# A two-block fp32 kernel on one core: projections of the unnormalised, scaled residual behind two norms, and other places for the delta rule's inverse

## The chip, the cores and the metric

The chip is a Trainium2; the program runs on one core of it. The metric is the device time of one execution in microseconds (us), lower is better. TensorE (PE) multiplies, VectorE (DVE) and ScalarE (ACT) work on tiles and read TensorE's results in PSUM, GpSimd (POOL) works on tiles in SBUF, SyncE (SP) issues most of the loads.

## What is computed

Two model blocks on x of 512 tokens by 1024 features, all in fp32. The first block is a hybrid layer (gated delta rule beside dilated attention), the second a layer with adaptive scale and shift, two attentions and a gated FFN.

```python
h = rms_norm(x, norm_w); proj = h @ w_in            # block 1
y_dn = deltanet_branch(...)     # inverse of (I + A) per chunk, then a scan over chunks
x = x + concat([y_dn, y_att]) @ w_out
h = _rmsnorm(x, norm1_g) * (1.0 + scale1) + shift1  # block 2, first norm
proj = h @ w_in_2               # its first 512 columns: the queries of the window attention
x = x + gate1 * (merged @ w_out_2)
h2 = _rmsnorm(x, norm2_g) * (1.0 + scale2) + shift2 # second norm
u = h2 @ w_up; a, g = split(u); a = conv3(a)        # causal, per feature, + conv_b
x = x + gate2 * ((gelu(a) * g) @ w_down)
```

For a column block W of a projection, `(x * r * s + shift) @ W` is `r * ((x * s) @ W) + shift @ W`, where r is one number per token (the reciprocal root mean square) and s one per feature.

## The kernel before

Activations lie transposed (feature on the partition, 512 tokens along it), eight tiles `xT[:, kt]` of 128 features. Each fp32 product is made of three fp32r ones: weights are split into `whi` (ScalarE, `hi(n)`, line 1153) and `wlo` (GpSimd, `lo(n)`, line 438), activations into `h_hi` (`hh`) and `h_lo` (`hl`), and `three` (line 639) issues hi·hi, hi·lo and lo·hi. Weights come in numbered blocks n of 1024 by 256, with two buffers each of `raw`, `whi` and `wlo`; a block gives two output tiles T of 24 matmuls each. `hi(n)` waits until both tiles of block n-2 are done, `lo(n)` waits for `hi(n)`, and the load of n+2 waits for both. Every engine runs its own instructions strictly in the order in which they are written, and semaphores tie them.

- Preparation of the delta rule. `gate_steps(norm_steps, w)` (lines 589 and 680) spreads tiles 29 to 32 (the attention gate, blocks 15 and 16) over eight `head_sum`s (842), four steps of three matmuls to each. ScalarE takes each head sum through `rsqrt` (three activations) and, after the fourth, does `hi(N_S1)` for block 17; VectorE finishes each. Then a loop over four chunks c: TensorE makes products, transposes and two broadcasts (859), ScalarE exponentials, `kbe`, `ktail`, `vb`, VectorE the chain of lines 1765 to 1787 that ends in `X[:, c]`. `X`, `XT`, `AT`, `P1` lie over `h_hi` and `h_lo`, so the gate tiles must be done before.
- Inverse in six levels (906 on), `kbe` and `vb` products, the scan over four chunks. ScalarE and GpSimd split the attention half into `hh[:, 4:8]`, `hl[:, 4:8]` behind the inverse; each chunk's delta half is multiplied, split and subtracted (VectorE 1839, POOL 501, ACT 1376, POOL 503).
- Output projection (blocks 17 to 20, tiles 33 to 40): tiles 33 and 34 start with the attention half (kt 4 to 7) and then wait for the last `h_lo`. VectorE adds each tile to `xT` (1846), ScalarE squares it (1176), and TensorE sums the squares with `norm_sum` (677), two after each block but the first and four at the end.
- First norm: `rsqrt`, `newton`, then per kt: VectorE `nhf` (1570), ScalarE bias and `h_hi` (1393, 1396), VectorE `h_lo` (1502). Block 21 (tiles 41, 42, queries) starts with the first `h_lo`, kt by kt; block 22 follows, then 23. On ScalarE `hi(22)` stands ahead of the eight `h_hi`, `hi(23)` behind the evacuation of tiles 41 and 42.
- Second norm: the same, after the projection of tiles 91 to 98. Block 46 gives tiles 99 and 100 (both halves of the first up tile), block 47 tiles 101 and 102; `hi(48)` stands behind the Gelu of tile 99.

## Time and profile before

| | |
|---|---|
| median of 3 runs | 1252.33 us (1248.83 to 1252.34) |
| the profiled execution, its own time | 1250.68 us |
| its span on the profile | 1248.9 us |
| TensorE busy | 1154.6 us, 92% |
| VectorE, ScalarE, GpSimd busy | 609.1, 501.9, 495.1 us |
| mean granted TensorE clock | 0.971 of full |

The page gives the shares and the chain of work that ended last; idle time of an engine that is off this chain costs nothing. In the timelines a matmul's own duration overlaps the next one's, so the pace of matmuls is read from start to start. The span is 1.8 us shorter than the execution's own time.

### The profile page before, as it was taken

Reading aid. Unit: us, or ns where it says so; the run is one execution under the profiler, and the core shown is the slowest. Engines: PE = TensorE matmul, PEld = TensorE weight load, DVE = VectorE, ACT = ScalarE, POOL = GpSimd, SP = SyncE. Lnnn points to the kernel's source line nnn. Section 1 sums busy time; section 2 is a strip of 40 time slices with the busy share of each in tenths; the row PEclk is TensorE's granted clock in tenths of the full one; section 3 lists DMA queues with packets and bytes.
Section 4 is the critical chain, followed back from the end, with each engine's and each line's share of the span. In section 5 each row is a group of like instructions: output and inputs, shape, how many; then the busy total and the mean of one; then the engine's idle time right before and its main releaser. Section 6 shows DMA issues by size and latency. Waiting matters only on the chain.

```text
span 1248.9 us, 15616 instructions
## 1 busy us (share of the span) xinstructions
PE 1154.6 (92%) x5616; PEld 912.3 (73%) x5616; DVE 609.1 (49%) x1191; ACT 501.9 (40%) x826; POOL 495.1 (40%) x387
## 2 busy tenths in 40 slices
PE   6998999996798797999999998997999999989997
PEld 5775777674697575777777766875888888878886
DVE  4376887546673425356666666425433334320003
ACT  5446444365343326344434455425433233311124
POOL 4443332344322352433333232443444555534443
PEclk9998999989899898999999997998999999999999
DMA  8576465510120032334441221342233333322221
GB/s 170 135 158 133 124 135 129 142 34 1 49 88 1 15 117 85 99 121 135 137 129 56 68 68 34 102 135 84 68 101 101 91 85 93 101 101 69 99 67 68
DMA packets 114286, 116.32 MB, mean 93 GB/s; under 512 B 4817, under 2 KB 97191, under 8 KB 114228
## 3 DMA queue, kind: packets, MB, share of 16 engines
q1 hardware_dynamic: 98800, 86.58, 25.6%
q10 hardware_dynamic: 14212, 26.13, 6.6%
q0 software_dynamic: 1216, 2.83, 0.7%
q8 instruction: 36, 0.59, 0.2%
q14 instruction: 22, 0.18, 0.0%
HBM read 113.41 MB, written 2.12 MB: 93 GB/s over the span
## 4 chain that ended last, share of the span: by engine, by line
PE 85%; DVE 6%; ACT 4%; issue 1%; DMA 1%; POOL 1%; SPq 0%; ACTq 0%; DVEq 0%
PE bank L642 23%; PE bank L643 22%; PE bank L644 22%; PE bank L792 3%; PE bank L817 2%; PE bank L800 2%; PE bank L913 2%; PE bank L924 2%; DMA raw<-w_in 1%; PE bank L677 1%; PE bank L721 1%; PE bank L937 1%; DVE nhf L1570 1%; DVE h_lo L1502 1%; ACT whi L1158 1%
## 5 line engine op out<-in xcount | busy, mean ns | idle before, releaser
L448 POOL TENSOR_TENSOR wlo<-raw,whi 128x512 fp32r<-128x512 f32 x312 | 421.5, 1381 | 606.9 <-ACT whi L1158 606.8
L642 PE MATMUL bank<-h_hi,whi 128*128 128x512 f32 x1016 | 417.0, 410 | 26.1 <-DVE h_lo L1502 17.6
L643 PE MATMUL bank<-h_lo,whi 128*128 128x512 f32 x1016 | 400.8, 394 | 0.0
L644 PE MATMUL bank<-h_hi,wlo 128*128 128x512 f32 x1016 | 400.1, 394 | 0.0
L642 PEld LDWEIGHTS bank<-h_hi,whi 128*128 128x128 f32 x1016 | 194.0, 191 | 92.0 <-issue 37.0
L644 PEld LDWEIGHTS bank<-h_hi,wlo 128*128 128x128 f32 x1016 | 193.4, 190 | 42.4
L643 PEld LDWEIGHTS bank<-h_lo,whi 128*128 128x128 f32 x1016 | 194.0, 191 | 40.1 <-issue 3.4
L1158 ACT ACTIVATE whi<-raw 128x2048 fp32r<-128x2048 f32 (+1 forms) x79 | 150.2, 1901 | 174.4 <-PE bank L644 159.6
L1279 ACT ACTIVATE pT_a<-bank 128x256 f32<-128x256 f32 (+3 forms) x80 | 32.4, 405 | 195.1 <-PE bank L800 195.1
L642 PE MATMUL bank<-ffn_hi,whi 128*128 (+1 forms) x176 | 70.3, 399 | 4.1 <-DVE ffn_lo L1502 4.1
L1599 DVE SCALAR_TENSOR_TENSOR ada_acc<-ada_w,small,ada_acc 128x512 f32<-128x512 f32 x84 | 71.2, 848 | 0.0
L643 PE MATMUL bank<-ffn_lo,whi 128*128 (+1 forms) x176 | 70.0, 398 | 0.0
L644 PE MATMUL bank<-ffn_hi,wlo 128*128 (+1 forms) x176 | 70.0, 398 | 0.0
L1952 DVE SCALAR_TENSOR_TENSOR x_res<-bank,modc,x_res 128x512 f32<-128x512 f32 x8 | 6.0, 751 | 119.8 <-PE bank L644 119.8
L1472 ACT ACTIVATE fg<-fc 128x512 f32<-128x512 f32 x22 | 13.9, 632 | 110.9 <-DVE fc L1942 110.9
L1265 ACT ACTIVATE s_a<-s_a,small 128x256 f32<-128x256 f32 (+3 forms) x96 | 50.6, 528 | 2.0 <-DVE small L1678 2.0
L1502 DVE TENSOR_TENSOR ffn_lo<-ff,ffn_hi 128x512 f32 x22 | 27.2, 1238 | 39.9 <-ACT ffn_hi L1475 39.9
L1675 DVE CUSTOM_DVE_ANT_0 s_a<-bank,abase 128x256 f32<-128x256 f32 (+3 forms) x64 | 28.1, 439 | 37.3 <-PE bank L792 36.5
L1698 DVE TENSOR_SCALAR p_a<-s_a,small 128x256 f32<-128x256 f32 (+3 forms) x80 | 44.8, 560 | 2.8
L1946 DVE TENSOR_TENSOR ff<-bank,fg 128x512 f32<-128x512 f32 x22 | 15.2, 692 | 57.4 <-PE bank L644 56.7
L642 PEld LDWEIGHTS bank<-ffn_hi,whi 128*128 128x128 f32 x176 | 33.4, 190 | 12.5 <-issue 4.5
L643 PEld LDWEIGHTS bank<-ffn_lo,whi 128*128 128x128 f32 x176 | 33.5, 190 | 8.1
(310 smaller groups left out, 1483.7 us busy)
## 6 DMA issues: line engine op xcount, KB each, us to landing
raw<-w_in SPq DMA_DIRECT2D x66, 512.0 KB, 5.6
ada_w<-w_ada ACTq DMA_DIRECT2D x96, 256.0 KB, 2.9
raw<-w_up SPq DMA_DIRECT2D x44, 512.0 KB, 4.6
raw<-w_down SPq DMA_DIRECT2D x22, 512.0 KB, 4.0
raw<-w_out SPq DMA_DIRECT2D x16, 512.0 KB, 4.5
...
```

Of the source, the lines that this page charges most:

```text
L448: ins = pool.tensor_tensor(wlo[s][:, c], raw[s][:, c], whi[s][:, c].bitcast(F32), ALU.subtract)
L642: pe.matmul(ps, wh, h_hi, start=start, stop=False)
L643: pe.matmul(ps, wh, h_lo, start=False, stop=False)
L644: return pe.matmul(ps, wl, h_hi, start=False, stop=stop)
L792: pe.matmul(bank[QK[g % 2]][:, 0:mp["k"].shape[-1]], mp["q"], mp["k"], start=True, stop=True)\
L1158: act.activation(used(whi[s], n), used(raw[s], n), ACT.Copy).then_inc(S["hi_ready"], 1)
L1265: act.activation(s_[g % (2 * M)][:, 0:n], s_[g % (2 * M)][:, 0:n], ACT.Exp, bias=stat[:, 1:2], scale=maps[g]["slope"], accum_out=stat[:, 2 ...
L1279: act.activation(pT_[w % 2][:, 0:n], bank[TB[w % 2]][:, 0:n], ACT.Copy).then_inc(S["att_pT"], 1)
L1502: return dve.tensor_tensor(dst, src, high.bitcast(F32), ALU.subtract).then_inc(S[done], 1)
L1599: ins = dve.scalar_tensor_tensor(ada_acc[:, :], ada_w[p % 4][:, :], csil[:, kt:kt + 1], ada_acc[:, :], op0=ALU.mult, op1=ALU.add)
L1675: link(dve.tensor_tensor_reduce(out=s_[g % (2 * M)][:, 0:n], in0=bank[QK[g % 2]][:, 0:n], in1=mp["bias"], scale=1.0, scalar=-3e38, op0=ALU ...
L1698: ins = dve.tensor_scalar(p, s, stat[:, 3:4], None, ALU.mult)
```

## The change

1. Inverse. `X` and `XT` lie in place of v and k (`qkv` tiles 8 to 11 and 4 to 7), `AT` and `P1` over the attention's keys and values. `h_hi` and `h_lo` stay whole during the preparation, so tiles 31 and 32 move into it: `norm_steps` gives two steps to each head sum and 3, 3, 3, 3, 4 steps after them (tile 30 in bank 7, tiles 31 and 32 in bank 3). Tile 31 ends with the second step of chunk 1, and that chunk's third step opens tile 32 in the same bank, after VectorE has emptied it. GpSimd makes the diagonals of chunks 0 and 1 ahead of the squares. `grow` and `brow` are the two broadcasts, apart. `hi(N_S1)` keeps its place behind the fourth `rsqrt`.
2. Scan and output projection. The attention half is split before the last products of the inverse; scan outputs use banks 6, 5, 4, 7; three tiles (33 to 35) start with the attention half; VectorE does the last chunk's gate product and `h_lo`.
3. Both norms. ScalarE writes `raw_h = xT * s` beside each square, VectorE `raw_l`; squares are added on VectorE for kt 0 to 5, so three `norm_sum`s stand where eight stood. `raw_gemm` multiplies blocks 21 and 46 by the scaled residual while the norm is still being made; VectorE builds `shift @ W` from 8 operations on 256 columns (`weight_shift`), and applies r and the shift to the finished tiles (`raw_queries`, `raw_ups`) behind `h_lo` of kt 4. Blocks 22 and 47 now are the ones paced by `h_lo`. `h_hi` takes one activation instead of two. Loads of blocks 23 and 48 wait for `weight_shift`.

```diff
-X = at("dn_X", [P, TT, DN_H, P], offset=split_at)[0]
-XT = at("dn_XT", [P, TT, DN_H, P], offset=split_at + 8192)[0]
-AT = at("dn_AT", [P, TT, DN_H, P], offset=split_at + 24576)[0]
-P1 = at("dn_P1", [P, TT, DN_H, P], offset=split_at + 16384)[0]
+X, XT = (qkv[:, f:f + 4, :].rearrange("p h (c i) -> p c h i", c=TT) for f in (8, 4))
+AT = at("dn_AT", [P, TT, DN_H, P], offset=U + 49152)[0]
+P1 = at("dn_P1", [P, TT, DN_H, P], offset=U + 57344)[0]
...
+raw_h, raw_l = (at(f"raw_h{k}", [P, KT, SEQ], F32R, offset=U + 49152 + 16384 * k)[0] for k in range(2))
...
+    for s in range(2):
+        weights(N_S2 + s, cols(w_in2, 256 * s))
+    sp.wait_ge(S["w_shift"], 1)
+    with sp.Fori(1, 8) as i:
...
+    pool.wait_ge(S["dn_ktr"], 2 * c + 1)
...
+    def diagonals(c):
+        pool.tensor_tensor(P1[:, c % 2], over(gdec[:, 4 * c:4 * c + 4]), each(m(C_TRIU)), ALU.mult).then_inc(S["dn_gtri"], 1)
+        pool.tensor_tensor(P1[:, 2 + c % 2], over(beta[:, 4 * c:4 * c + 4]), each(ident), ALU.mult).then_inc(S["dn_gtri"], 1)
+    pool.wait_ge(S["att_pv"], 32)
+    pool.wait_ge(S["g_ready"], 1)
+    pool.wait_ge(S["in_masks"], 16)
+    diagonals(0)
+    diagonals(1)
...
-    pool.wait_ge(S["tile_ready"], T_S1)
...
+    for c in (2, 3):
+        pool.wait_ge(S["dn_grow"], c - 1)
+        pool.wait_ge(S["dn_brow"], c - 1)
+        diagonals(c)
+        start_xt(pool, c - 2)
+    start_xt(pool, 2)
+    start_xt(pool, 3)
...
+SCAN_OUT = (6, 5, 4, 7)
 def gate_bank(T):
-    return bank[T % 2]
+    return bank[{30: 7, 31: 3, 32: 3}.get(T, T % 2)]
 FILL_N, FILL_T = N_S2 + 3, T_S2 + 6
 dil_steps = lambda w: min(8 + 4 * (w + 1), 128)
-norm_steps = lambda w: 128 + 4 * (w + 1)
+norm_steps = lambda w: 130 + 2 * w if w < 8 else 144 + 3 * (w - 7) + w // 12
...
+    def norm_sum(tag, part):
+        if part == 0:
+            pe.wait_ge(S["n_acc"], before(tag, "acc") + 5)
+        else:
+            pe.wait_ge(S["rms_sq"], before(tag, "sq") + 6 + part)
+        mm = pe.matmul(bank[2][:, :], m(C_INVD), (nacc, nsq[0], nsq[1])[part][:, :], start=part == 0, stop=part == 2)
+        if part == 2:
+            mm.then_inc(S["rms_sum"], 1)
+    def raw_gemm(tag, n, T):
+        pe.wait_ge(S["lo_ready"], n + 1)
+        norm_sum(tag, 0)
+        norm_sum(tag, 1)
+        for u in range(2):
+            bank_free(T + u)
+        for kt in range(KT):
+            pe.wait_ge(S["raw_lo"], before(tag, "sq") + kt + 1)
+            for u in range(2):
+                mm = three(ring(T + u)[:, :], n % 2, kt * 256 + u * P, raw_h[:, kt, :], raw_l[:, kt, :],
+                           kt == 0, kt == KT - 1)
+                if kt == KT - 1:
+                    mm.then_inc(S["tile_ready"], 1)
+            if kt == 0:
+                norm_sum(tag, 2)
+        pe.wait_ge(S["w_shift"], before(tag, "c") + 1)
+        for u in range(2):
+            pe.matmul(bank[7][:, 64 + u:65 + u], wshift[:, u * P:(u + 1) * P], m(C_ONE)[:, 0:1], start=True, stop=True)
...
-                evac(pe, T - 2)
+                evac(pe, T - 2 if T != 32 else 31)
+                if T == 30:
+                    pe.wait_ge(S["mod_add"], ADA_DN // 8)
...
+    def grow(c):
+        pe.wait_ge(S["dn_gtri"], 2 * c + 1)
+        if c < 2:
+            evac(pe, 28 + c)
+        else:
+            pe.wait_ge(S["dn_exp"], c - 1)
+        pe.matmul(bank[c % 2][:, :], m(C_ONE), P1[:, c % 2].rearrange("p h i -> p (h i)"), start=True, stop=True)\
+            .then_inc(S["dn_grow"], 1)
+    def brow(c):
+        pe.wait_ge(S["dn_gtri"], 2 * c + 2)
+        if c == 0:
+            pe.wait_ge(S["nt_done"], 13)
+        else:
+            pe.wait_ge(S["dn_dtb"], c)
+        pe.matmul(bank[2][:, :], m(C_STRIL), P1[:, 2 + c % 2].rearrange("p h i -> p (h i)"),
+                  start=True, stop=True).then_inc(S["dn_brow"], 1)
     for w in range(8):
         gate_steps(norm_steps, w)
+        if w == 4:
+            grow(0)
...
+    brow(0)
+    pe.wait_ge(S["nt_done"], 14)
+    gate_steps(norm_steps, 8)
...
-            broadcasts(c + 1)
+            grow(c + 1)
+        gate_steps(norm_steps, 9 + c)
+        if c + 1 < TT:
+            brow(c + 1)
...
+    first = [(T_S1 + k, N_S1 + k // 2, k % 2) for k in range(3)]
+    pe.wait_ge(S["att_lo"], 4)
+    for half in (1, 0):
+        if half == 0:
+            pe.wait_ge(S["dn_lo"], 3)
+            pe.wait_ge(S["dn_lo_last"], 1)
+        for T, n, u in first:
+            if half:
+                pe.wait_ge(S["lo_ready"], n + 1)
+                bank_free(T)
+            for kt in range(4 * half, 4 * half + 4):
+                mm = three(ring(T)[:, :], n % 2, kt * 256 + u * P, hh[:, kt, :], hl[:, kt, :], kt == 4, kt == 3)
+            if half == 0:
+                mm.then_inc(S["tile_ready"], 1)
+    gemm(N_S1 + 1, T_S1 + 3, (1,))
+    for j in range(2, 4):
+        gemm(N_S1 + j, T_S1 + 2 * j)
+    raw_gemm("n1", N_S2, T_S2)
     fold(ADA_S1 // 8)
-    for j in range(1, 3):
-        gemm(N_S2 + j, T_S2 + 2 * j)
+    gemm(N_S2 + 1, T_S2 + 2, ready=(S["rms_lo"], before("n1", "lo") + 1))
+    gemm(N_S2 + 2, T_S2 + 4)
...
+    raw_gemm("n2", N_S5, T_S5)
     fold(ADA_S4 // 8)
-    gemm(N_S5, T_S5, ready=(S["rms_lo"], before("n2", "lo") + 1))
-    gemm(N_S5 + 1, T_S5 + 2)
+    gemm(N_S5 + 1, T_S5 + 2, ready=(S["rms_lo"], before("n2", "lo") + 1))
...
+    def residual(tag, kt, g):
+        if kt >= 3:
+            act.wait_ge(S["n_acc"], before(tag, "acc") + kt - 2)
+        act.activation(nsq[kt % 2][:, :] if kt else nacc[:, :], xT[:, kt, :], ACT.Square).then_inc(S["rms_sq"], 1)
+        act.activation(raw_h[:, kt, :], xT[:, kt, :], ACT.Copy, scale=g[:, kt:kt + 1]).then_inc(S["raw_hi"], 1)
...
+    for p in range(4):
+        act.wait_ge(S["att_mix"], p + 1)
+        act.activation(hh[:, 4 + p, :], qk_att[:, p, :], ACT.Copy).then_inc(S["att_hi"], 1)
...
-        act.wait_ge(S["rms_sum"], before(tag, "sum") + KT)
+        act.wait_ge(S["rms_sum"], before(tag, "sum") + 1)
         rsqrt(bank[2][:, :], nry[0][:, :], nry[1][:, :], "rms_rs")
         hi(n)
         for kt in range(KT):
             act.wait_ge(S["rms_hf"], before(tag, "hf") + kt + 1)
-            act.activation(nhf[kt % 2][:, :], nhf[kt % 2][:, :], ACT.Identity,
-                           bias=modc[:, shift + kt:shift + kt + 1]).then_inc(S["rms_aff"], 1)
-            act.wait_ge(S["rms_aff"], before(tag, "aff") + kt + 1)
-            act.activation(hh[:, kt, :], nhf[kt % 2][:, :], ACT.Copy).then_inc(S["rms_hi"], 1)
+            act.activation(hh[:, kt, :], nhf[kt % 2][:, :], ACT.Identity,
+                           bias=modc[:, shift + kt:shift + kt + 1]).then_inc(S["rms_hi"], 1)
...
-            if j < 2:
+            if j == 0:
+                evac(act, T)
+                act.activation(q_a2[:, t, :], q_a2[:, t, :], ACT.Identity, bias=c_col[:, t:t + 1]).then_inc(S["q2_ready"], 1)
+            elif j == 1:
...
+    def up_tile(s, i, first):
+        T = T_S5 + 2 * s
+        if first:
+            act.wait_ge(S["f_conv"], 1)
+        else:
+            evac(act, T, i)
+        act.activation(fg[s][:, :], fc[s][:, :], ACT.Gelu).then_inc(S["f_gelu"], 1)
+        hi(N_S5 + s + 2, i)
...
+    def residual_lo(tag, kt, g):
+        if 1 <= kt <= 5:
+            dve.wait_ge(S["rms_sq"], before(tag, "sq") + kt + 1)
+            if kt >= 2:
+                dve.wait_ge(S["n_acc"], before(tag, "acc") + kt - 1)
+            dve.tensor_tensor(nacc[:, :], nacc[:, :], nsq[kt % 2][:, :], ALU.add).then_inc(S["n_acc"], 1)
+        dve.wait_ge(S["raw_hi"], before(tag, "sq") + kt + 1)
+        dve.scalar_tensor_tensor(raw_l[:, kt, :], xT[:, kt, :], g[:, kt:kt + 1], raw_h[:, kt, :].bitcast(F32),
+                                 op0=ALU.mult, op1=ALU.subtract).then_inc(S["raw_lo"], 1)
+    def weight_shift(n, shift):
+        dve.wait_ge(S[f"raw_full{n % 2}"], 32 * (n // 2 + 1))
+        link(dve.tensor_scalar(wshift[:, :], raw[n % 2][:, 0:256], modc[:, shift:shift + 1], None, ALU.mult))
+        for kt in range(1, KT):
+            ins = dve.scalar_tensor_tensor(wshift[:, :], raw[n % 2][:, 256 * kt:256 * kt + 256], modc[:, shift + kt:shift + kt + 1],
+                                           wshift[:, :], op0=ALU.mult, op1=ALU.add)
+            if kt < KT - 1:
+                link(ins)
+        ins.then_inc(S["w_shift"], 1)
...
-                rest(hl[:, kt - 1, :], buf[(kt - 1) % 2][:, :], hh[:, kt - 1, :], "rms_lo")
+                dve.scalar_tensor_tensor(hl[:, kt - 1, :], nhf[(kt - 1) % 2][:, :], modc[:, shift + kt - 1:shift + kt],
+                                         hh[:, kt - 1, :].bitcast(F32), op0=ALU.add, op1=ALU.subtract).then_inc(S["rms_lo"], 1)
+            if kt == 5:
+                raw_tiles()
...
-    dve.wait_ge(S["tile_ready"], 33)
...
+        gate_tiles(norm_steps, 9 + c)
...
+            if e == TT - 1:
+                mx4, tok = four(mixf[e % 2][:, :]), slice(e * P, (e + 1) * P)
+                dve.wait_ge(S["dn_scaled"], e + 1)
+                dve.tensor_tensor(mx4, mx4, zs[:, 0:4, tok], ALU.mult).then_inc(S["dn_mix_last"], 1)
+                dve.wait_ge(S["dn_hi"], e + 1)
+                rest(hl[:, 0:4, tok], mx4, hh[:, 0:4, tok], "dn_lo_last")
...
+            if kt >= 1:
+                residual_lo("n1", kt - 1, g1c)
+            if kt == 6:
+                weight_shift(N_S2, 0)
+    residual_lo("n1", 7, g1c)
...
+    def raw_queries():
+        dve.wait_ge(S["ada_fold"], ADA_S1 // 8 + 1)
+        link(dve.tensor_tensor(c_col, bank[7][:, 64:66], q_scale, ALU.mult))
+        for t in range(2):
+            T = T_S2 + t
+            dve.wait_ge(S["tile_ready"], T + 1)
+            dve.scalar_tensor_tensor(q_a2[:, t, :], ring(T)[:, :], q_scale[:, t:t + 1], nry[1][:, :], op0=ALU.mult, op1=ALU.mult)\
+                .then_inc(S[f"evac{T % 4}"], 1)
+    norm_h("n1", g1c, 0, raw_queries)
...
+    def raw_ups():
+        dve.wait_ge(S["ada_fold"], ADA_S4 // 8 + 1)
+        link(dve.tensor_copy(c_col, bank[7][:, 64:66]))
+        for g in range(2):
+            T = T_S5 + g
+            dve.wait_ge(S["tile_ready"], T + 1)
+            dve.tensor_tensor(mA[g][:, :], ring(T)[:, :], nry[1][:, :], ALU.mult).then_inc(S[f"evac{T % 4}"], 1)
+            evac(dve, T)
+        link(dve.tensor_scalar(mA[0][:, :], mA[0][:, :], c_col[:, 0:1], None, ALU.add))
+    norm_h("n2", g2c, 24, raw_ups)
```

## Rows read from the trace of the kernel before

**Rows 1.** The page: share of the span of the chain that ended last, by engine

```profile
PE 85%; DVE 6%; ACT 4%; issue 1%; DMA 1%; POOL 1%; SPq 0%; ACTq 0%; DVEq 0%
```

**Rows 2.** The view of stretches: busy us (instructions) of each engine, granted clock, DMA

```profile
core 0: us, PE busy (x) PEld busy (x) DVE busy (x) ACT busy (x) POOL busy (x), PEclk, DMA share, GB/s
283.00:326.50 43.50, 24.79 (x132) 17.25 (x130) 31.18 (x46) 25.66 (x82) 21.55 (x17) 0.92 0.00 1
...
475.50:491.00 15.50, 7.27 (x25) 4.99 (x25) 13.08 (x14) 11.16 (x15) 6.59 (x4) 0.78 0.24 78
```

**Rows 3.** Timeline, preparation: start us, us, engine, line, tile, [idle before it, releaser]

```profile
274.85 1.90 ACT L1158 ACTIVATE whi<-raw 128x2048 fp32r<-128x2048 f32 x1
276.65 0.67 ACT L1184 ACTIVATE dn_ryy<-bank,small 128x512 f32<-128x512 f32 x1
...
291.20 0.15 DVE L1770 TENSOR_TENSOR small<-bank,small 128x4 f32<-128x4 f32 x1
...
301.60 0.15 DVE L1770 TENSOR_TENSOR small<-bank,small 128x4 f32<-128x4 f32 x1
...
325.86 0.73 DVE L1787 TENSOR_TENSOR dn_X<-dn_X,mats 128x512 f32<-128x512 f32 x1
...
307.40 0.63 PE L903 MATMUL bank<-mats,dn_AT 128*128 128x128 f32 x4 [3.23 <-ACT dn_vb L1334]
```

**Rows 4.** Timeline, VectorE, end of the scan

```profile
423.73 0.75 DVE L1839 SCALAR_TENSOR_TENSOR mixf<-bank,small,dn_ktail 128x512 f32<-128x512 f32 x1
```

**Rows 5.** Timeline, TensorE, end of the scan and output projection

```profile
428.43 0.80 PE L642 MATMUL bank<-h_hi,whi 128*128 128x512 f32 x1 [5.48 <-POOL h_lo L503]
...
431.58 0.48 PE L643 MATMUL bank<-h_lo,whi 128*128 128x512 f32 x1
...
442.37 0.39 PE L642 MATMUL bank<-h_hi,whi 128*128 128x512 f32 x1
...
446.45 1.88 PE L677 MATMUL bank<-nsq,mats 128*128 128x512 f32 x4
```

**Rows 6.** The chain in order of time: start us, us, what

```profile
446.62 1.72 PE bank L677 x4
```

**Rows 7.** Timeline, first norm: TensorE, then VectorE, ScalarE and GpSimd

```profile
471.75 3.78 PE L677 MATMUL bank<-nsq,mats 128*128 128x512 f32 x8
483.37 0.76 PE L642 MATMUL bank<-h_hi,whi 128*128 128x512 f32 x1 [7.84 <-DVE h_lo L1502]
...
477.61 0.75 DVE L1506 SCALAR_TENSOR_TENSOR nry<-bank,small,nry 128x512 f32<-128x512 f32 x1 [4.31 <-ACT nry L1186]
...
479.12 2.43 DVE L1570 SCALAR_TENSOR_TENSOR nhf<-x_res,small,nry 128x512 f32<-128x512 f32 x2
481.47 1.75 DVE L1502 TENSOR_TENSOR h_lo<-nhf,h_hi 128x512 fp32r<-128x512 f32 x1
...
490.96 0.75 DVE L1570 SCALAR_TENSOR_TENSOR nhf<-x_res,small,nry 128x512 f32<-128x512 f32 x1
...
498.90 1.92 ACT L1158 ACTIVATE whi<-raw 128x2048 fp32r<-128x2048 f32 x1
...
508.97 1.20 ACT L1410 ACTIVATE swa_q<-bank 64x512 f32<-64x512 f32 x2 [4.24 <-PE bank L644]
...
479.45 6.59 POOL L448 TENSOR_TENSOR wlo<-raw,whi 128x512 fp32r<-128x512 f32 x4 [10.38 <-ACT whi L1158]
500.89 5.03 POOL L448 TENSOR_TENSOR wlo<-raw,whi 128x512 fp32r<-128x512 f32 x4 [14.85 <-ACT whi L1158]
```

**Rows 8.** Timeline, second norm and the first up-projection blocks

```profile
853.43 3.78 PE L677 MATMUL bank<-nsq,mats 128*128 128x512 f32 x8
...
889.56 0.39 PE L642 MATMUL bank<-h_hi,whi 128*128 128x512 f32 x1
...
880.29 0.75 DVE L1942 SCALAR_TENSOR_TENSOR fc<-bank,colB,fc 128x510 f32<-128x510 f32 x1
...
883.59 5.50 POOL L448 TENSOR_TENSOR wlo<-raw,whi 128x512 fp32r<-128x512 f32 x4 [15.86 <-ACT whi L1158]
```

More of the change, by code:

```diff
@@ L495, in _ @@
                     .then_inc(S["att_lo"], 1)
-            for e in range(TT):
+            for e in range(TT - 1):
                 tok = slice(e * P, (e + 1) * P)
@@ L1364, in _ @@
                         act.wait_ge(S["dn_osum"], c - 1)
-                    act.activation(Dk[c % 2][:, :, :], four(bank[4 + c][:, :]), ACT.Square).then_inc(S["dn_osq"], 1)
+                    act.activation(Dk[c % 2][:, :, :], four(bank[SCAN_OUT[c]][:, :]), ACT.Square).then_inc(S["dn_osq"], 1)
                 if 1 <= c <= TT:
@@ L1514, in _ @@
             dve.memset(eps, EPS).then_inc(S["scal_done"], 1)
+            for h in range(4):
+                dve.memset(q_scale[64 * (h % 2):64 * (h % 2) + 64, h // 2:h // 2 + 1], HD ** -0.5 / SWA_SLOPES[h])
             def diag(t):
```

165 lines of the change are left out of this document (70 added, 95 removed).

## The prediction

> **What bounds the kernel now.** I read the chain of work that ended last, then the view of stretches, then the timelines where TensorE stands idle. TensorE carries 85% of the chain [rows 1], so time can come only from stretches where it waits, from work taken off it there, or from its clock. There are three such places. In the preparation of the delta rule TensorE is busy 24.79 of 43.5 us [rows 2]: VectorE and ScalarE hand each chunk to and fro, and TensorE waits for `vb` (3.23 us in front of the transposes of one chunk) [rows 3]. Behind the scan it waits 5.48 us for the last `h_lo`, which begins with the `mixf` of rows 4, and then runs at half clock: from 428.43 to 431.58 seven matmuls take 0.45 us each, while the 18 between 442.37 and 446.45 take 0.227 [rows 5]. At the norms it ends its own work with four norm sums, waits 7.84 us and is paced by `h_lo` afterwards; the clock granted there is 0.78 [rows 2, 7]. Norm sums inside a projection cost 1.72 us a pair on the chain [rows 6]. Elsewhere TensorE is dense.
>
> **The preparation.** Two of four gate tiles leave the head sums, so TensorE is faster there: two steps and a sum are 6 x 0.227 + 0.86 = 2.2 us instead of 3.6. ScalarE needs about 2.0 us per head sum (three activations of 0.67 [rows 3]), VectorE about 2.2. But `hi(N_S1)`, 1.90 us [rows 3], keeps its place behind the fourth `rsqrt` and waits for tile 30, which now ends behind the seventh block of steps. I trace it from 253 us: the first sum waits for the squares, which stand behind four diagonal operations on GpSimd; the fourth `rsqrt` ends near 268.9, tile 30 near 272.6, so ScalarE stands 3.7 us. Four more `rsqrt`s then end at 282.4 and VectorE's last normalised q at 285.9. Before, VectorE opened chunk 0 at 291.20 [rows 3]: 5.3 us won.
>
> Then the chunks. The later three took (326.59 - 301.60)/3 = 8.3 us each, the first 10.4 [rows 3]. Three steps are 9 x 0.227 = 2.05 us of TensorE, and in most chunks they fit under the wait of 3.23 us for `vb` [rows 3], so they cost nothing; if ScalarE were faster they would cost up to 2.05 each. Chunk 0 has less cover: +0.6. In chunk 1 the third step opens tile 32 in tile 31's bank: TensorE waits until VectorE, in its own order, has scaled q and copied tile 31 (0.7), and only then come the step (0.7), `brow` (0.9) and the transposes (0.5) on which VectorE waits for `X`. Queued behind the waiting step are the diagonals of chunk 3 on GpSimd too, which are in time. That is +3.0 us, and +1 if the clock falls in the idle 3.7 us before it. Chunk 3 pays 0.6 for copying tile 32. Together +4.2, against 5.3 won: the stage gives -1.1 us. Bounds: -5.3 if the chunks absorb all, +3 if the clock falls and each chunk pays its 2.05. The relocated `X` and `XT` are read and written in four runs of 128, as VectorE already does for q; I price this at zero. GpSimd's transposed copies only wait for a product that has long been made.
>
> **Scan end and output projection.** From the last `mixf` (end 424.48 [rows 4]) to the first matmul at 428.43 there are now two VectorE operations and one activation: 2.1 to 3.2 us with hand-overs, so the matmuls start near 427.1: -1.3. Three tiles instead of two have done their attention half by then, 12 matmuls: -2.7; the wait shrinks from 5.48 to 1.6 us, and I take the half clock as gone: 7 x (0.45 - 0.227) = -1.6 [rows 5]. Two pairs of norm sums disappear: 2 x 1.72 = -3.4 [rows 6]. A new wait takes some back. Tile 34 ends at 427.1 + 24 x 0.227 = 432.5; after it VectorE adds it (0.9), ScalarE squares and makes `raw_h` (1.3), then does `hi(19)` (1.9) and GpSimd `lo(19)` (5.5) [rows 7, 8]: ready at 442.2, while TensorE is there after 60 matmuls, at 440.7. +1.5. Sum -7.5: the projection ends at 464.2 instead of 471.75 [rows 7].
>
> **First norm.** I count from the end E of the projection. VectorE's last two tiles carry more: behind the add of kt 6 stand an ada piece, a sum of squares, `raw_l` and the eight operations of `weight_shift`, and the add of kt 7 waits behind them. A row for this form on 256 columns is missing: half of the 0.75 us of `nhf` (0.38) is the low end, the 1.75 of an operation beside GpSimd [rows 7] the high one. I take 0.45 with the hand-over, as it is near the same engine's undisturbed rate: 3.6 us, so kt 7 is added at E + 1.7 and squared at E + 2.5. TensorE meanwhile does two sums and the first kt of the raw block and needs that square at E + 3.1: covered. The last sum ends at E + 4.0, where before the four sums ended at E + 3.6; `rsqrt` and `newton` follow as before, `newton` at E + 6.1 (before 477.61 - 471.75 = 5.9). TensorE finishes the raw block, the small products and the fold at E + 15 without a stall. So the wait of 7.84 us is filled.
>
> What is late next is the weights. `lo(22)`, 6.59 us beside VectorE, ends at E + 14.6, just in time. Block 22 is now the one paced by `h_lo`. `nhf` of kt 6 begins at `newton` + 13.3 (490.96 - 477.61) [rows 7]; now `raw_queries` (two operations of 0.75) stands there, so `h_lo` of kt 5 comes at E + 23.0 and of kt 7 at E + 25.2, and block 22 ends at E + 27.2. But `hi(23)` stands on ScalarE behind the eight `h_hi` and behind the shift of tiles 41 and 42: it begins at E + 25.8, takes 1.92, and `lo(23)` 5.03 to 5.5 [rows 7]. Block 23 can begin at E + 33.0; TensorE idles 5.8 us, as long as the 5.48 that cost it half the clock [rows 5], so +1.6. Before, block 22 ended and 23 began at 508.8 = E + 37.0 [rows 7]. Net -4.0 + 1.6 = -2.4. Bounds: -9.8 if the weights were there (E + 27.2, no cold start), +0.5 if the split is slowed to 6.59 and the projection's successor too.
>
> **Second norm.** Two pairs of norm sums in the projection before it: -3.4 [rows 6]. Then the same picture, with a longer tail in front of the weights: `raw_ups` (2.2 us), `h_lo` of kt 7 at E + 25.6, then the three convolution operations (880.29 + 0.75 is their end before [rows 8]) end at E + 28.1; from that end to the end of `lo(48)` there were 883.59 + 5.50 - 881.04 = 8.1 us [rows 8]. Block 48 can begin at E + 36.2. Before, it began at 889.56 = 853.43 + 36.1 [rows 8]: no gain at all, since the chain of Gelu, `hi`, `lo` was already just in time there. TensorE ends block 47 nine us early and waits, and starts at half clock: +1.6. Sum -1.8. Bounds -12 (weights in time) to +2.
>
> **Sum.** -1.1 - 7.5 - 2.4 - 1.8 = -12.8 us. Against the profiled execution's 1250.68 that is 1237.9; the median of the runs shown is 1.65 higher, and I forecast for the median: 1239 us. Attention, the inverse and the FFN loop keep their instructions; I take them as unchanged.
>
> **Rivals.** *A, weights in time*: the late blocks 23 and 48 are not late, because ScalarE or GpSimd run ahead of what I traced. Both norms then give their full 9 to 10 us: 1250.7 - 1.1 - 7.5 - 9.8 - 3.4 - 9.0 = 1220, 1221 on the median's scale. For it: before, `lo(23)` ended at 505.92, 2.9 us ahead of block 23 [rows 7]. Against it: that ScalarE's order puts both splits behind the whole norm.
>
> *B, the preparation loses*: each chunk pays its steps and the clock falls in it: +3 instead of -1.1, and the wait behind the scan still costs the clock: 1245. The stretch already runs at 0.92 of full clock [rows 2], for it; TensorE is denser now, against it.
>
> *C, slower than before*: the chain on VectorE at the end of each projection. Operations with two SBUF inputs take 1.75 us, against 0.75 undisturbed, while GpSimd splits weights [rows 7]. If the eight of `weight_shift` ran at that price, the square of kt 7 would come 8 x 1.3 = 10.4 us later, with 0.6 us of cover, and both norms with all that follows would move by 9.8: 1239 + 19.6 = 1259. It decides the sign from about 1.3 us per operation (12.8/2 + 0.6 = 7.0 us more over eight). Against it: `lo(21)` and `lo(46)` end 1 to 2 us before E, so at most a few of the eight lie beside them. The Trainium skill (GPSIMD Engine Reference, 1. Specifications) says that GpSimd's SBUF interfaces are shared with VectorE and contended by instructions "with two SBUF inputs"; by that rule `weight_shift` and `raw_l` are exposed while `raw_queries` and `raw_ups`, which read PSUM, are not. The trace agrees so far: `newton`'s PSUM operation keeps 0.75 and `h_lo` takes 1.75 [rows 7]; with three of eight exposed each norm would be 3 x 1.3 - 0.6 = 3.3 us worse, 1246 in all.
>
> *D, nothing is gained in the norms or at the scan* (the last `h_lo` no earlier, the fill cancelled): only the norm sums and the 12 matmuls remain: 1252.3 - 6.8 - 2.7 = 1243.
>
> **Chances.** Forecast (1232 to 1243) 0.62, A 0.08, B 0.13, C 0.04, D 0.10, other 0.03. The range must leave out no more than 2 in 10: it reaches over B and D up to 1248 and down to 1229, and leaves A and C out. A measurement of this kernel tells 0.3%, 3.8 us, from no change: faster by more 0.94, within 0.02, slower 0.04.
>
> **What would show it.** Right: no wait for `h_lo` of 7 us at either norm; instead two waits for GpSimd's `wlo`, near 6 us at block 23 and 9 us at block 48, each with slow matmuls behind it, and one of about 1.5 us at block 19; ScalarE idle for 3 to 4 us ahead of `whi` of block 17; TensorE idle for about 4 us in chunk 1 of the preparation, released by the copy of tile 31; `weight_shift` at 0.4 to 0.5 us each; first matmuls of the delta half 3.9 - 1.3 = 2.6 us behind the last `mixf`. Wrong: `wlo` in time (A), the raw block stopping behind its first kt for the squares (C), chunks of 10 us and more (B).

## The result, and the profile after

The changed kernel takes 1248.06 us (median of 10 runs, 1245.89 to 1249.69) against 1252.03 us for the kernel before (10 runs beside it): ratio 0.9963, 95% interval 0.995 to 0.9977. I had forecast 1239 us. The sign is right, with less than a third of the size, and the time stands at the far edge of the range, 1248. The profiled execution took 1246.01 us with a span of 1244.2, 4.7 less than before, where the sum said 12.8.

The page, share of the chain that ended last by engine ([rows 1] before):

```profile
PE 77%; DVE 8%; issue 5%; ACT 4%; POOL 3%; DMA 1%; SPq 0%; ACTq 0%; DVEq 0%; POOLq 0%
```

TensorE's share fell from 85% to 77% with nearly the same work (busy 1152.9 us): it now waits in more places, and GpSimd, which was 1%, appears with 3%.

**Preparation.** The stretch of the chunks ([rows 2] has it before; same columns), then the timelines ([rows 3]; start us, us, engine, line, tile, idle before and its releaser):

```profile
282.00:328.90 46.90, 33.93 (x167) 26.53 (x165) 29.20 (x45) 21.93 (x76) 15.65 (x12) 0.79 0.00 1
```

```profile
272.00 1.91 ACT L1218 ACTIVATE whi<-raw 128x2048 fp32r<-128x2048 f32 x1 [3.91 <-PE bank L662]
...
286.10 0.15 DVE L1871 TENSOR_TENSOR small<-bank,small 128x4 f32<-128x4 f32 x1
297.89 0.15 DVE L1871 TENSOR_TENSOR small<-bank,small 128x4 f32<-128x4 f32 x1
310.90 0.15 DVE L1871 TENSOR_TENSOR small<-bank,small 128x4 f32<-128x4 f32 x1
319.23 0.15 DVE L1871 TENSOR_TENSOR small<-bank,small 128x4 f32<-128x4 f32 x1
...
305.35 0.77 PE L660 MATMUL bank<-h_hi,whi 128*128 128x512 f32 x1 [4.38 <-DVE att_gate L1832]
305.92 0.63 PE L661 MATMUL bank<-h_lo,whi 128*128 128x512 f32 x1
```

ScalarE stands 3.91 us in front of block 17's split, and chunk 0 opens 5.1 us sooner. Chunk 1 takes 13.0 us: TensorE waits 4.38 us for the copy of tile 31 and comes out of it at half clock. The granted clock of the stretch fell from 0.92 to 0.79.

**Projection.** TensorE's timeline ([rows 5]):

```profile
428.08 0.47 PE L660 MATMUL bank<-h_hi,whi 128*128 128x512 f32 x1 [1.62 <-DVE h_lo L1577]
...
443.70 0.50 PE L660 MATMUL bank<-h_hi,whi 128*128 128x512 f32 x1 [1.78 <-POOL wlo L462]
444.04 0.39 PE L661 MATMUL bank<-h_lo,whi 128*128 128x512 f32 x1
...
445.24 0.63 PE L662 MATMUL bank<-h_hi,wlo 128*128 128x512 f32 x1
445.67 0.63 PE L660 MATMUL bank<-h_hi,whi 128*128 128x512 f32 x1
```

The wait behind the scan shrank from 5.48 to 1.62 us and keeps the clock. The new wait for block 19 is there, 1.78 us, and a moment later the matmuls start 0.43 us apart instead of 0.23.

**Norms.** TensorE, VectorE, ScalarE and GpSimd at the first norm, TensorE at the second ([rows 7, 8]); E is the start of the first norm sum, 467.23 and 845.10:

```profile
472.11 1.12 PE L698 MATMUL bank<-nsq,mats 128*128 128x512 f32 x2 [1.62 <-ACT nsq L1237]
501.20 0.80 PE L660 MATMUL bank<-h_hi,whi 128*128 128x512 f32 x1 [5.12 <-POOL wlo L462]
501.79 0.63 PE L661 MATMUL bank<-h_lo,whi 128*128 128x512 f32 x1
...
463.41 1.78 DVE L1647 TENSOR_TENSOR nacc<-nacc,nsq 128x512 f32<-128x512 f32 x1
465.12 1.77 DVE L1649 SCALAR_TENSOR_TENSOR raw_h<-x_res,small,raw_h 128x512 fp32r<-128x512 f32 x1
467.19 3.61 DVE L1657 SCALAR_TENSOR_TENSOR wshift<-raw,modc,wshift 128x256 f32<-128x256 f32 x7
470.72 0.68 DVE L1954 TENSOR_TENSOR x_res<-x_res,bank 128x512 f32<-128x512 f32 x1
475.32 0.75 DVE L1581 SCALAR_TENSOR_TENSOR nry<-bank,small,nry 128x512 f32<-128x512 f32 x1 [1.87 <-ACT nry L1248]
...
494.23 1.90 ACT L1218 ACTIVATE whi<-raw 128x2048 fp32r<-128x2048 f32 x1
...
496.21 9.86 POOL L462 TENSOR_TENSOR wlo<-raw,whi 128x512 fp32r<-128x512 f32 x8 [12.39 <-ACT whi L1218]
...
882.43 0.79 PE L660 MATMUL bank<-h_hi,whi 128*128 128x512 f32 x1 [8.01 <-POOL wlo L462]
```

The 7.84 us for `h_lo` are gone. In their place stand a wait of 1.62 us for the square of kt 7 (its add at 470.72 comes behind `weight_shift`), and waits of 5.12 and 8.01 us for the weights of blocks 23 and 48, with half clock behind each.

Cut at events that both kernels have, the two traces compare so (us; the same cuts for the variants that follow, one profiled execution each; the projection is cut from the first matmul of the delta half, the wait ahead of block 19 included):

| kernel | attention to chunk 0 | chunks to first masked product | E to `newton`, both norms | projection | E to second attention | E to end, second norm |
|---|---|---|---|---|---|---|
| before | 39.73 | 37.55 | 5.86, 5.86 | 43.32 | 50.35 | 389.32 |
| changed | 35.54 | 44.91 | 8.09, 7.92 | 39.15 | 49.83 | 392.97 |
| e1 | 39.12 | 37.69 | 8.10, 7.91 | 37.55 | 49.62 | 392.88 |
| e2 | 34.44 | 39.82 | 8.10, 7.91 | 37.54 | 50.15 | 392.42 |
| e3 | 29.00 | 44.24 | 8.09, 7.93 | 37.56 | 49.62 | 393.36 |
| e4 | 34.50 | 43.84 | 8.09, 7.91 | 37.56 | 47.59 | 391.16 |
| e5 | 35.53 | 44.58 | 6.78, 6.85 | 37.56 | 48.95 | 392.08 |
| e6 | 34.51 | 43.86 | 8.09, 7.91 | 37.54 | 45.28 | 388.58 |
| e7 | 34.60 | 44.91 | 8.10, 7.91 | 35.70 | 49.84 | 392.98 |
| e8 | 28.65 | 39.63 | 6.77, 6.83 | 37.55 | 47.58 | 391.65 |
| e9 | 28.85 | 39.77 | 6.77, 6.84 | 35.72 | 43.82 | 386.29 |
| e10 | 28.70 | 39.67 | 6.78, 6.84 | 35.72 | 43.79 | 386.73 |
| changed, once more | 34.66 | 44.94 | 8.09, 7.92 | 39.16 | 49.80 | 392.99 |

### The profile page after: what moved, and what is told of

The parts are those of the page before. It is cut to its first block, busy times and chain, and to the rows that moved or that the text cites. A ratio compares the mean times of both kernels' runs of the same rounds, so it can differ in the third digit from the quotient of the medians.

```text
span 1244.2 us, 15603 instructions
## 1 busy us (share of the span) xinstructions
PE 1152.9 (93%) x5604; PEld 914.8 (74%) x5604; DVE 648.4 (52%) x1246; ACT 487.1 (39%) x814; POOL 492.5 (40%) x385
## 4 chain that ended last, share of the span: by engine, by line
PE 77%; DVE 8%; issue 5%; ACT 4%; POOL 3%; DMA 1%; SPq 0%; ACTq 0%; DVEq 0%; POOLq 0%
PE bank L660 21%; PE bank L661 20%; PE bank L662 20%; POOL wlo L462 3%; PE bank L836 3%; PE bank L861 2%; PE bank L844 2%; PE bank L970 2%; PE bank L981 1%; DMA raw<-w_in 1%; ACT whi L1218 1%; PE bank L765 1%; PE bank L994 1%; DVE nhf L1670 1%; DVE att_qk L1733 1%
## 5 line engine op out<-in xcount | busy, mean ns | idle before, releaser
L660 PE MATMUL bank<-h_hi,whi 128*128 128x512 f32 x984 | 407.5, 414 | 28.9 <-POOL wlo L462 16.6
L661 PE MATMUL bank<-h_lo,whi 128*128 128x512 f32 x984 | 390.2, 397 | 0.0
L662 PE MATMUL bank<-h_hi,wlo 128*128 128x512 f32 x984 | 389.3, 396 | 0.0
L660 PEld LDWEIGHTS bank<-h_hi,whi 128*128 128x128 f32 x984 | 189.2, 192 | 92.9 <-issue 37.8
L662 PEld LDWEIGHTS bank<-h_hi,wlo 128*128 128x128 f32 x984 | 188.8, 192 | 41.5
L661 PEld LDWEIGHTS bank<-h_lo,whi 128*128 128x128 f32 x984 | 189.0, 192 | 40.2 <-issue 4.2
L1577 DVE TENSOR_TENSOR ffn_lo<-ff,ffn_hi 128x512 f32 (+1 forms) x22 | 27.5, 1249 | 39.4 <-ACT ffn_hi L1544 39.4
```

What stands on the lines that cost most here:

```text
L660: pe.matmul(ps, wh, h_hi, start=start, stop=False)
L661: pe.matmul(ps, wh, h_lo, start=False, stop=False)
L662: return pe.matmul(ps, wl, h_hi, start=False, stop=stop)
L1577: return dve.tensor_tensor(dst, src, high.bitcast(F32), ALU.subtract).then_inc(S[done], 1)
```

## The experiments

All variants start from the changed kernel. Where a gain over the changed kernel is given in us, it is the difference of the two ratios to the kernel before, times 1252, the changed one taken at 0.9967, the mean of its two measurements; their intervals are 0.15 to 0.3% wide on each side, so a gain under 2 us of one variant is not settled by its time alone, and the stretch it aims at is the better witness.

**e1, the gate tiles back in the head sums**

```diff
-            return bank[{30: 7, 31: 3, 32: 3}.get(T, T % 2)]
+            return bank[T % 2]
...
-        norm_steps = lambda w: 130 + 2 * w if w < 8 else 144 + 3 * (w - 7) + w // 12
+        norm_steps = lambda w: min(128 + 4 * (w + 1), 160)
...
-                if w == 4:
-                    grow(0)
...
+            grow(0)
             brow(0)
```

The waits that belong to the banks go with it, and the first broadcast `grow(0)` stands behind the head sums again, so the edit undoes a little more than the tiles.

> Undoes one part: all four gate tiles are computed between the head sums again; X and XT in place of k and v, the early diagonals and everything behind the preparation stay as changed. Theory P (the tiles that were moved into the chunks cost there what the head sums gain, 42.7 us for four chunks where 35.4 stood before, and the miss in the preparation is theirs): chunk 0 opens near 290.4 (before: 39.9 us behind the end of the attention), the chunks take 35 to 36 us, the first product of the inverse comes near 325.8 instead of 328.90, and the kernel takes about 1245 us, 3 less than the changed kernel. Rival R (the relocated X and XT, or the copies on GpSimd that now wait for the transposes, make the chunks longer, not the tiles): the chunks stay above 40 us with the tiles gone, chunk 0 opens late as well, and the kernel gets slower than the changed one, 1251 to 1253.

Measured: 1246.08 us, ratio 0.9951 (0.9932 to 0.9971). The chunks take 10.41, 8.43, 8.31 and 10.54 us to the first masked product, within 0.15 of before each, though `X` and `XT` lie in place of k and v and the diagonals come early. Chunk 0 opens 39.12 us behind the attention, 3.6 later than in the changed kernel. So P holds: the relocation costs nothing that shows, and the moved tiles (with `grow(0)`) cost the chunks 7.2 us for the 3.6 to 4.6 that they give the head sums.

**e2, tile 32 opened one chunk later**

```diff
-norm_steps = lambda w: 130 + 2 * w if w < 8 else 144 + 3 * (w - 7) + w // 12
+norm_steps = lambda w: 130 + 2 * w if w < 8 else (147, 150, 152, 156, 160)[w - 8]
```

> Changes one size: tile 32 opens in chunk 2 instead of chunk 1 (steps in the four chunks 3, 2, 4, 4 instead of 3, 3, 3, 4), so TensorE need not wait in chunk 1 for the copy of tile 31. Theory P1 (that wait of 4.38 us and the half clock behind it are what chunk 1 lost): chunk 1 takes 8.5 to 9 us instead of 13.0, chunk 2 0.7 more, the first product of the inverse comes near 325.3, the kernel takes about 1244.5 us. Rival (chunk 1 is long because its chain through VectorE and ScalarE is, and the wait only shows it): chunk 1 stays above 11 us, released by vb or the transposes instead, and the time stays within 1 us of 1248.

Measured: 1245.57 us, ratio 0.994 (0.9921 to 0.9959). TensorE's timeline in chunk 1, where the changed kernel shows the 4.38 us:

```profile
302.20 0.40 PE L662 MATMUL bank<-h_hi,wlo 128*128 128x512 f32 x1
303.66 1.10 PE L909 MATMUL bank<-dn_P,mats 128*128 128x512 f32 x2 [1.06 <-DVE dn_attnT L1878]
305.30 0.63 PE L960 MATMUL bank<-mats,dn_AT 128*128 128x128 f32 x4 [0.55 <-ACT dn_vb L1396]
```

Chunk 1 takes 8.56 us instead of 13.0, chunk 2 8.33 with four steps in it, and the clock of the stretch is 0.91 again. One step of three matmuls, in a bank that was not free yet, cost 4.4 us with the half clock behind it. With this table of steps the chunks pay 2.3 us for two tiles, and the preparation is 3.0 us shorter than before instead of 3.2 us longer.

**e3, block 17 split behind the eighth `rsqrt`**

```diff
-                if j == 3:
+                if j == 7:
                     hi(N_S1)
```

> Moves one instruction: ScalarE splits block 17 behind the eighth rsqrt instead of the fourth, where it stood 3.91 us for tile 30. Theory P2 (that stand and the 1.9 us of the split are in series with the head sums' chain): chunk 0 opens near 280.5 instead of 286.10, a little of it is lost again in chunk 0 because TensorE is closer to it, and the kernel takes 1243 to 1244 us. Rival (TensorE's own steps and sums would be next: tile 30 ends near 272 whatever ScalarE does): chunk 0 opens at 283 to 284, or the chunks take back what it gains, and the kernel takes 1246 to 1248.

Measured: 1242.19 us, ratio 0.993 (0.9908 to 0.9953). ScalarE around the split:

```profile
277.38 0.67 ACT L1246 ACTIVATE dn_ryy<-bank,small 128x512 f32<-128x512 f32 x1
278.08 0.63 ACT L1247 ACTIVATE dn_ry<-dn_ryy 128x512 f32<-128x512 f32 x1
278.75 0.63 ACT L1248 ACTIVATE dn_ryy<-dn_ry 128x512 f32<-128x512 f32 x1
279.28 1.90 ACT L1218 ACTIVATE whi<-raw 128x2048 fp32r<-128x2048 f32 x1
```

It no longer waits for tile 30, and chunk 0 opens 29.0 us behind the attention instead of 34.5 to 35.5. That is the whole 3.91 + 1.90 us, and the chunks take none of it back. P2 holds.

**e5, `weight_shift` behind the last `residual_lo`**

```diff
                     if kt >= 1:
                         residual_lo("n1", kt - 1, g1c)
-                    if kt == 6:
-                        weight_shift(N_S2, 0)
             residual_lo("n1", 7, g1c)
+            weight_shift(N_S2, 0)
```

(the same at the second norm)

> Moves one group: in both norms VectorE does the eight weight_shift operations behind the last residual_lo instead of ahead of the add of kt 7. Theory N (the group delays the last square and with it the norm by 1.4 to 1.6 us): the third norm sum no longer waits, newton stands at E + 6.3 instead of E + 8.1 and E + 7.9 (E is the end of the projection), blocks 23 and 48 start up to 1.5 us sooner each, and the kernel takes about 1245.5 us. Rival (the group is only moved behind the square, where newton then waits for it, or the later load of the next weights costs as much): newton stays at E + 7.5 or later and the time stays at 1247 to 1249.

Measured: 1245.43 us, ratio 0.9949 (0.9932 to 0.9965). `newton` stands at E + 6.78 and E + 6.85, the waits of the third norm sums are gone, and both stretches behind are 0.9 us shorter. VectorE:

```profile
475.86 3.61 DVE L1657 SCALAR_TENSOR_TENSOR wshift<-raw,modc,wshift 128x256 f32<-128x256 f32 x7
479.38 0.75 DVE L1581 SCALAR_TENSOR_TENSOR nry<-bank,small,nry 128x512 f32<-128x512 f32 x1
```

`newton` now starts right behind the group, 0.5 us later than I expected: N holds for 1.1 to 1.3 of the 1.6 to 1.8 us.

**e4, TensorE kept busy in its waits for weights**

```diff
+            def warm(n):
+                for _ in range(n):
+                    pe.matmul(bank[4][:, :], m(C_ONE), mats[:, 0:4, :].rearrange("p n c -> p (n c)"), start=True, stop=True)
...
+            warm(2)
             for j in range(2, 4):
                 gemm(N_S1 + j, T_S1 + 2 * j)
...
+            warm(6)
             gemm(N_S2 + 2, T_S2 + 4)
...
+            warm(9)
             with pe.Fori(0, 10) as i:
```

> Adds work that no one reads: TensorE does 2, 6 and 9 extra products of 0.86 us ahead of its waits for the weights of blocks 19, 23 and 48 (waits of 1.78, 5.12 and 8.01 us), so it has next to no idle time there. Theory K (half the clock behind such a wait is its own cost, 2.4 and 2.9 us behind the two long ones): the starts of blocks 23 and 48 stay within 0.3 us of E + 34.0 and E + 37.3, the 11 and 14 slow matmuls behind them run at 0.23 us, and the kernel takes 1243 us, 5 less than the changed kernel. Rival (the extra products only fill; the clock is as low behind them, or the extra products lie beyond the end of the wait): as many slow matmuls as before and 1248 us or more.

Measured: 1244.03 us, ratio 0.9934 (0.9918 to 0.9951). TensorE at blocks 23 and 48:

```profile
496.57 4.45 PE L705 MATMUL bank<-mats 128*128 128x512 f32 x10
501.04 0.50 PE L660 MATMUL bank<-h_hi,whi 128*128 128x512 f32 x1
501.37 0.40 PE L661 MATMUL bank<-h_lo,whi 128*128 128x512 f32 x1
...
879.94 0.49 PE L660 MATMUL bank<-h_hi,whi 128*128 128x512 f32 x1 [0.26 <-POOL wlo L462]
```

The first row is cut by the view, which begins inside the six unread products; each product counts as two matmuls. Block 23 starts at E + 34.0 as before (E is 467.04 here) and block 48 at E + 37.3, and no slow matmul follows either. The stretches are 2.2 and 1.8 us shorter. Adding 17 products that no one reads makes the kernel 4 us faster: K holds, though behind block 48 only 1.8 us come through to the end, of the 2.7 by which its first 40 matmuls are faster than in the changed kernel. At block 19 the clock stays too, but six variants without extra products kept it there as well, so nothing follows for that place.

**e6, blocks 23 and 48 split inside the norms**

```diff
-            def norm_h(tag, shift, n):
+            def norm_h(tag, shift, n, early):
...
                 for kt in range(KT):
+                    if kt == early:
+                        hi(n + 1)
                     act.wait_ge(S["rms_hf"], before(tag, "hf") + kt + 1)
...
-            norm_h("n1", 0, N_S2 + 1)
+            norm_h("n1", 0, N_S2 + 1, 5)
...
-                if j >= 1:
+                if j >= 2:
                     hi(N_S2 + j + 1)
...
-            norm_h("n2", 24, N_S5 + 1)
+            norm_h("n2", 24, N_S5 + 1, 5)
...
-                hi(N_S5 + s + 2, i)
+                if not first:
+                    hi(N_S5 + s + 2, i)
```

> Moves one instruction in each norm: ScalarE splits block 23 (48) between its fifth and sixth h_hi instead of behind the norm and what follows it. Theory W (the order on ScalarE is what makes those weights late; GpSimd's split then lies beside VectorE's last three kt and slows their operations with two SBUF inputs from 0.75 to 1.75 us): h_lo of kt 7 ends 2.5 to 3 us later than E + 26.6, block 23 starts near E + 31 instead of 34.0 and block 48 near E + 31.5 instead of 37.3, with an idle time below 3 us ahead of them and without the half clock behind; 3.0 + 5.8 + 2.4 + 2.9 = 14 us at most, the kernel takes 1235 to 1238 us. Rival (the slower VectorE gives all of it back: block 22 (47) ends as late as its successor started): both starts within 1 us of E + 34.0 and E + 37.3, released by h_lo, and 1246 to 1249 us.

Measured: 1238.34 us, ratio 0.989 (0.9873 to 0.9906). GpSimd, then VectorE at the first norm, then TensorE at the second:

```profile
488.86 6.34 POOL L462 TENSOR_TENSOR wlo<-raw,whi 128x512 fp32r<-128x512 f32 x4 [5.43 <-ACT whi L1218]
```

```profile
487.58 0.75 DVE L1677 SCALAR_TENSOR_TENSOR h_lo<-nhf,modc,h_hi 128x512 fp32r<-128x512 f32 x1
...
488.43 1.41 DVE L1973 SCALAR_TENSOR_TENSOR swa_q<-bank,small,nry 128x512 f32<-128x512 f32 x2
...
490.63 1.75 DVE L1677 SCALAR_TENSOR_TENSOR h_lo<-nhf,modc,h_hi 128x512 fp32r<-128x512 f32 x1
492.41 1.66 DVE L1673 SCALAR_TENSOR_TENSOR nhf<-x_res,small,nry 128x512 f32<-128x512 f32 x1
```

```profile
868.08 0.80 PE L660 MATMUL bank<-h_hi,whi 128*128 128x512 f32 x1 [3.09 <-DVE h_lo L1677]
```

Neither block waits for its weights any more. The price is seen on VectorE, where `h_lo` of kt 7 ends 2.9 us later against E than in the changed kernel: beside GpSimd's split an operation with two SBUF inputs goes from 0.75 to 1.75 us, and TensorE waits 1.64 and 1.69 us for `h_lo` at the first norm and 3.09 us, with half clock behind, at the second. What is left is 4.55 us at the first norm (3.0 + 2.4 expected) and 4.39 at the second (5.8 + 2.9 expected), 9.6 us by the ratios, a little less than expected. W holds, and its largest piece was half as large as I had it, since `h_lo` and the weights of block 49 (a wait of 1.66 us) are late next. The two products read from PSUM (1.41 us for both) run at their own rate beside GpSimd. By the Trainium skill (GPSIMD Engine Reference, 1. Specifications), GpSimd's SBUF interfaces are shared with VectorE, whose instructions with two SBUF inputs contend for them; by that rule, the trace agrees.

**e7, block 19 split ahead of kt 1's residual**

```diff
-                if j >= 1:
+                if j >= 2:
                     hi(N_S1 + j + 1)
                 for kt in (2 * j, 2 * j + 1):
+                    if kt == 1:
+                        hi(N_S1 + 2)
```

> Moves one instruction: ScalarE splits block 19 ahead of the residual of kt 1 instead of behind it. Theory S (the wait of 1.78 us at block 19 and the half clock behind it, 1.9 us in one execution, come from that order): block 19 starts without a wait and the projection takes 37 instead of 39.15 us; the kernel takes 1246 us, or 1244.5 if the clock fell in every execution. Rival (the split still waits for tile 34 and is no earlier, or delays the residual and the add of the next tiles): the wait stays above 1 us and the time at 1248.

Measured: 1246.84 us, ratio 0.9946 (0.9929 to 0.9964). ScalarE at the split:

```profile
438.09 1.92 ACT L1218 ACTIVATE whi<-raw 128x2048 fp32r<-128x2048 f32 x1 [0.81 <-PE bank L662]
```

The split starts 0.81 us after ScalarE is free, as tile 34 ends, and the wait at block 19 is gone: the projection takes 35.70 us (37 expected), 1.85 less than the 37.55 of the variants and 3.45 less than the changed kernel. S holds. The time itself, 2.6 us less by the ratios, has intervals too wide to tell 2 us from 3.5.

**e8, the edits of e2, e3 and e5 together**

> Three moves together: tile 32 in chunk 2, the split of block 17 behind the eighth rsqrt, weight_shift behind the last residual_lo. If they are independent, as theories P1, P2 and N have it, the stretch from the end of the first attention to the first masked product of the inverse takes 80.45 - 6.2 - 7.2 = 67.0 us (the changed kernel 80.45, each move alone 74.26 and 73.24) and newton stands at E + 6.8; by the medians of the single runs 2.9 + 4.1 + 1.7 = 8.7 us, so 1239.4 us. Rival (the two moves of the preparation win the same time, since TensorE ends its head sums no earlier): that stretch takes 72 us or more and the kernel 1242.

Measured: 1236.12 us, ratio 0.9869 (0.9852 to 0.9885). From the end of the attention to the first masked product 28.65 + 39.63 = 68.3 us where 67.0 were expected, `newton` at E + 6.77 and E + 6.83. In these stretches the moves add up but for 1.3 us. The whole kernel gained 12.3 us by the ratios where the three single runs sum to 10.3 and 8.7 were expected from their medians; the intervals are too wide to call that more than adding up.

**The changed kernel again, e9 (e2, e3, e5, e6 and e7 together), and e10 (e9 with three unread products in block 47)**

The edit that e10 adds, in TensorE's loop over kt:

```diff
+                        if kt == 5 and n == N_S5 + 1:
+                            for _ in range(3):
+                                pe.matmul(bank[4][:, :], m(C_ONE), mats[:, 0:4, :].rearrange("p n c -> p (n c)"), start=True, stop=True)
                         if isinstance(ready, tuple):
                             pe.wait_ge(ready[0], ready[1] + kt)
```

> The changed kernel itself once more, beside the two combinations, so that all three stand against the same runs of the kernel before. Its own ratio was 0.9963; every theory expects 0.996 to 0.997. It tells too whether the half clock behind block 19 (11 slow matmuls in the profiled execution of the changed kernel, none in eight variants whose projection takes 37.55 us) comes again: if the projection takes 39.15 us once more, it belongs to the kernel, if 37.55, to that one execution.

> All five moves together: tile 32 in chunk 2, the split of block 17 behind the eighth rsqrt, weight_shift behind the last residual_lo, the splits of blocks 23 and 48 inside the norms, the split of block 19 ahead of the residual of kt 1. If they add, as theories P1, P2, N, W and S have it: the three together gave 0.9869, the splits inside 0.989 and block 19 0.9946 where the changed kernel has 0.9963, so 0.9869 - 0.0073 - 0.0017 = 0.978, about 1225 us. Rival (with weight_shift out of the way and the splits inside, VectorE's slowed operations set the pace in both norms, and the moves of the norms overlap): 0.982 or more, 1230 us.

> As the five moves together, with three products that no one reads on TensorE ahead of block 47's sixth kt, where it waits 3.09 us for h_lo once the split of block 48 is inside and then runs eight matmuls at half clock (the extra products take 2.6 us). Theory K (the clock's loss behind the wait is a cost of its own): 1.5 to 2 us less than the five moves. Rival (the next waits, for the weights of block 49, absorb it): no difference, within 0.5 us.

Measured: the changed kernel 1247.56 us, ratio 0.9972 (0.9955 to 0.9988); e9 1225.9 us, 0.9775 (0.9748 to 0.9802); e10 1224.39 us, 0.9769 (0.9744 to 0.9794). The changed kernel showed the half clock behind block 19 once more (39.16 us), so it comes back with that kernel. (The rows show eight slow matmuls each time, and seven variants near 37.55 us, e4 among them, where the expectation says 11 and eight.) e9 is where the sum of the single moves put it; by the ratios it takes 2.3% less than the kernel before and 1.9% less than the changed one (1.7% by the medians of the two).

TensorE in block 47 and at the weights of block 49, e9, then e10:

```profile
857.30 0.50 PE L660 MATMUL bank<-h_hi,whi 128*128 128x512 f32 x1 [3.52 <-DVE h_lo L1679]
...
875.80 0.50 PE L660 MATMUL bank<-h_hi,whi 128*128 128x512 f32 x1 [1.32 <-POOL wlo L462]
```

```profile
855.85 0.50 PE L660 MATMUL bank<-h_hi,whi 128*128 128x512 f32 x1 [0.96 <-DVE h_lo L1682]
...
874.31 0.50 PE L660 MATMUL bank<-h_hi,whi 128*128 128x512 f32 x1 [2.21 <-POOL wlo L462]
```

In e10 TensorE keeps its clock there, and the wait for block 49 grows from 1.32 to 2.21 us: it starts at E + 44.12 in one and E + 44.10 in the other (E 831.68 and 830.21). By its own stretch the rival of K holds here: from E to the end e9 takes 386.29 us and e10 386.73. The medians differ by the 1.5 us that K expected, but the ratios differ by 0.0006 with intervals of 0.0025 to 0.0027 on each side, and E itself comes 1.5 us sooner in e10, ahead of the extra products. So the cure that was worth 4 us in e4 shows no gain where the next wait is set by another engine.

## Why the prediction missed

| step | forecast | measured |
|---|---|---|
| chunk 0 opens | -5.3 | -4.2 (-5.1 the second time) |
| four chunks | +4.2 | +7.4 |
| inverse and scan | 0 | -1.4 |
| end of the scan to the delta half | -1.3 | -1.2 |
| output projection | -6.2 | -4.2 |
| first norm, to the second attention | -2.4 | -0.5 |
| second attention to S4's end | -3.4 | -3.3 |
| second norm to the end | +1.6 | +3.7 |
| ahead of all of it | 0 | -0.9 |
| sum, from the unrounded terms | -12.8 | -4.7 |

The steps that failed are terms of the sum that were too small, in the chunks, at block 19 and in both norms. They came to more than the miss, since two stretches priced at zero came out 2.3 us shorter ("ahead of all of it" and "inverse and scan"). Nothing in the prediction gives a reason for these, so half of the 4.7 us measured is luck and not forecast.

**The largest miss: "Together +4.2, against 5.3 won", in the chunks.** The mechanism was named (tile 32's step waits for tile 31's copy, with what stands behind it), its size was not: the wait is 4.38 us where I had 3.7, chunk 1 lost 4.7 us instead of 3.0, for I kept the half clock behind the wait out of the sum as "+1 if the clock falls", though the same text charged 1.6 us for waits of 5.8 us and more elsewhere. e2 removes the wait and gets 4.4 us back. Chunk 0 (+1.4 for 0.6) and the last chunk (+1.2 for 0.6) complete it. Rival B, with +3 for the stage, was the better description of it: the stage measured +3.2, at a clock of 0.79. But not every chunk paid, as B had it (chunk 2 took 8.33 us as before), and the wait behind the scan kept its clock.

**"Block 19: +1.5", with no loss of clock.** The wait was 1.78 us. That eight matmuls behind it run 0.2 us slower each, 1.6 us in all, I had not thought of at all; the projection shows it, 39.15 against 37.55 us. Whether the kernel is slower for it is not shown: from the first masked product to E the changed kernel takes 136.2 us and the six variants that wait there and keep the clock take 136.0 to 136.9, as their inverse and scan took 1.4 to 2.3 us longer. Only kernels without the wait are shorter there, e7 with 132.8 and e9 with 134.4 us.

**"newton at E + 6.1".** It came at E + 8.1 and E + 7.9. The eight operations took 0.49 us each, start to start, where I gave 0.45, but the two before them ran beside `lo(21)` at 1.78 and 1.77 us instead of 0.75, so the group began late: rival C's mechanism, on two operations and not on `weight_shift` itself. e5 shows that the order costs 1.1 to 1.3 us a norm.

**"+1.6 for the cold start" at blocks 23 and 48.** The starts came 1.0 and 1.1 us later than forecast, what was left of `newton`'s delay, and the slow matmuls cost 2.3 and 2.7 us against the same 40 matmuls in e4: 11 and 14 of them, where [rows 5] had shown 7. I had taken the price of one cold start as a constant. e4 gives 2.2 and 1.8 us back. The bound named for the first norm, -9.8 with the weights in time, stayed out of reach even with the split moved: e6, where the `h_lo` operations beside it slow down, gave 4.55 us.

**Right:** the stand of ScalarE (3.7 forecast, 3.91), the end of the scan, the norm sums and the 12 matmuls moved forward (37.55 us for the projection where the clock holds, 5.8 less than before; 6.2 forecast), the order of what would be late next, and the lengths of the two waits for weights (near 6 and 9 us forecast, 5.12 and 8.01). One new wait was taken as covered and was not, 1.62 and 1.43 us for the square of kt 7. The others were named; what was missing was the price of the instructions queued behind them and of the clock (0.7 and 1.1 us of the miss at blocks 23 and 48).
